# A decoder trunk's attention: three MLA pairs ahead of the diff pairs, and the bias built later

**Trace summary.** One profiled execution on the slowest core, in us unless ns is written; L12 is line 12 of the kernel. 1 busy time (PEld: TensorE's weight loads), 2 busy tenths in 40 slices (PEclk: granted clock), 3 DMA queues, 4 the chain that ended last, 5 costly groups with the idle time before them and its releaser, 6 DMA issues.

```text
span 1488.8 us, 20312 instructions
## 1 busy us (share of the span) xinstructions
PE 1363.4 (92%) x6604; PEld 1072.4 (72%) x6604; DVE 1121.9 (75%) x1560; ACT 889.7 (60%) x1355; POOL 18.7 (1%) x29
## 2 busy tenths in 40 slices
PE   3688987999997989859999999999999999999995
PEld 0666675777776767748878878788788787887883
DVE  6897764444445436578899899898998998998987
ACT  1544444333334546457777777777777777777774
POOL 0010000000000000000000000000000000000000
PEclk9898888999998987879999999999999999999997
DMA  9844543585852544209999899898998998998980
GB/s 361 309 170 169 232 193 127 198 319 211 332 173 97 213 157 174 85 31 347 335 359 343 338 347 355 336 341 337 357 343 339 343 355 339 337 364 328 348 307 28
DMA packets 57052, 401.14 MB, mean 269 GB/s; under 512 B 6448, under 2 KB 6832, under 8 KB 9776
## 3 DMA queue, kind: packets, MB, share of 16 engines
q1 hardware_dynamic: 56720, 399.52, 71.5%
q10 hardware_dynamic: 288, 1.05, 0.2%
HBM read 399.49 MB, written 1.05 MB: 269 GB/s over the span
## 4 chain that ended last, share of the span: by engine, by line
PE 74%; DVE 5%; issue 3%; ACT 2%; DVEq 0%; POOL 0%; ACTq 0%; POOLq 0%
PE bank L1271 22%; PE bank L1272 22%; PE bank L1273 21%; PE bank L1286 2%; PE bank L1483 2%; PE bank L1567 1%; DVE w_lo L450 1%; PE bank L1309 1%; PE bank L1358 1%; PE bank L1387 1%; ACT w_hi L444 1%; PE bank L1579 1%; PE bank L1580 1%; PE bank L1371 0%; ACT h L600 0%
## 5 line engine op out<-in xcount | busy, mean ns | idle before, releaser
L450 DVE TENSOR_TENSOR w_lo<-raw,w_hi 128x1024 fp32r<-128x1024 f32 (+2 forms) x666 | 769.2, 1207 | 115.5 <-ACT w_hi L444 115.3
L444 ACT ACTIVATE w_hi<-raw 128x1024 fp32r<-128x1024 f32 (+2 forms) x666 | 653.2, 1041 | 76.6 <-PE bank L1273 74.7
L1271 PE MATMUL bank<-w_hi,xg_hi 128*128 128x512 f32 x704 | 286.7, 407 | 4.1 <-DVE xg_lo L1212 4.1
L1272 PE MATMUL bank<-w_lo,xg_hi 128*128 128x512 f32 x704 | 279.6, 397 | 0.0
L1273 PE MATMUL bank<-w_hi,xg_lo 128*128 128x512 f32 x704 | 279.0, 396 | 0.0
L1271 PE MATMUL bank<-w_hi,TH 128*128 128x512 f32 (+2 forms) x440 | 171.5, 390 | 6.5 <-DVE w_lo L450 4.3
L1272 PE MATMUL bank<-w_lo,TH 128*128 128x512 f32 (+2 forms) x440 | 167.9, 382 | 0.0
L1273 PE MATMUL bank<-w_hi,TL 128*128 128x512 f32 (+2 forms) x440 | 167.7, 381 | 0.0
L1271 PEld LDWEIGHTS bank<-w_hi,xg_hi 128*128 128x128 f32 x704 | 132.9, 189 | 32.6 <-issue 4.3
L1273 PEld LDWEIGHTS bank<-w_hi,xg_lo 128*128 128x128 f32 x704 | 132.7, 189 | 31.8
L1272 PEld LDWEIGHTS bank<-w_lo,xg_hi 128*128 128x128 f32 x704 | 133.1, 189 | 28.0
(11 more groups left out here) (232 smaller groups left out, 1283.3 us busy)
## 6 DMA issues: line engine op xcount, KB each, us to landing
raw<-in_w_moe SPq DMA_DIRECT2D x266, 1024.0 KB, 4.8
raw<-in_w_static SPq DMA_DIRECT2D x103, 1024.0 KB, 5.0
raw<-in_w_static SPq DMA_DIRECT2D x8, 576.0 KB, 4.5
raw<-in_w_static SPq DMA_DIRECT2D x4, 768.0 KB, 16.9
x<-in_x SPq DMA_DIRECT2D x1, 1024.0 KB, 8.8
out<-xn SPq DMA_DIRECT2D x2, 512.0 KB, 2.7
gate_a<-in_b_ada ACTq DMA_DIRECT2D x1, 512.0 KB, 8.6
gate_f<-in_b_ada ACTq DMA_DIRECT2D x1, 512.0 KB, 11.9
```

What stands on the lines that cost most here:

```text
L444: nc.scalar.activation(w_hi[:, u.hi_slot, hs], raw[:, u.slot, cs], ACT.Copy).then_inc(hi_ready, 1)
L450: nc.vector.tensor_tensor(w_lo[:, u.slot, cs], raw[:, u.slot, cs], w_hi[:, u.hi_slot, hs].bitcast(F32), ALU.subtract).then_inc(lo_ready, 1)
L1271: nc.tensor.matmul(dst, hi, wh, start=first, stop=False)
L1272: nc.tensor.matmul(dst, hi, wl, start=False, stop=False)
```

**Old kernel.**

| what | value |
|---|---|
| time, median of 3 (lowest, highest) | 1493.85 us (1492.93, 1494.84) |
| profiled execution: its time, its span | 1490.63 us, 1488.8 us |
| busy share: TensorE, VectorE, ScalarE | 92%, 75%, 60% |
| 0 to 45 us: TensorE, VectorE, ScalarE busy | 15.60, 31.95, 7.29 us; DMA share 0.93 |
| 45 to 110 us | 53.05, 56.09, 33.20 us; DMA share 0.61 |
| 110 to 137 us | 20.03, 20.73, 10.32 us; DMA share 0.35 |
| 137 to 172 us | 31.20, 28.52, 16.17 us; DMA share 0.60 |
| 172 to 200 us | 25.91, 17.33, 17.64 us; DMA share 0.74 |
| granted TensorE clock in these five stretches | 0.94, 0.89, 0.78, 0.87, 0.87 |

**Computes.**

```python
D_MODEL = 1024; SEQ = 256; DEPTH = 2; Q_BLOCK = 128
DIFF_HEADS = 4; DIFF_QK_DIM = 64; MLA_HEADS = 8; MLA_NOPE_DIM = 64; MLA_ROPE_DIM = 32
N_BUCKETS = 32; MAX_EXACT = 16; MAX_DISTANCE = 128

def diff_attention(q, k, v, lam, positions, rel_bias):
    for i in range(s // Q_BLOCK):
        q0, q1 = i * Q_BLOCK, (i + 1) * Q_BLOCK
        dist = positions[:, q0:q1, None] - positions[:, None, :q1]
        bias = transpose(rel_bias[rel_bucket(dist)], (0, 3, 1, 2))
        logits = einsum('bqhmd,bkhmd->bhmqk', q[:, q0:q1], k[:, :q1]) * scale + bias[:, :, None]
        p = softmax(where(causal, logits, -inf))
        outs.append(einsum('bhqk,bkhd->bqhd', p[:, :, 0] - lam * p[:, :, 1], v[:, :q1]))

def mla_attention(q_nope, q_rope, k_nope, k_rope, v):   # same blocks, no bias
    logits = (q_nope . k_nope + q_rope . k_rope) * scale
    outs.append(softmax(where(causal, logits, -inf)) @ v)

for l in range(DEPTH):
    h = rms_norm(x, g_attn[l]) * (1 + sc_a) + sh_a          # sh, sc, gt from silu(c) @ w_ada[l] + b_ada[l]
    dq, dk, dv, mq, mkv = split(h @ w_in[l])
    q = rms_norm(mq) @ w_uq;  kv = rms_norm(mkv[:256]) @ w_ukv;  rope on q's and mkv's last parts
    x = x + (1 + gt_a) * (concat(rms_norm(o_diff), o_mla) @ w_o[l])
    h = rms_norm(x, g_ffn[l]) * (1 + sc_f) + sh_f
    x = x + (1 + gt_f) * (swiglu(h) if l % 2 == 0 else top-2-of-8 expert swiglu(h))
out = rms_norm(x, g_final)
```

**Modification.** Attention takes the pairs as MLA 0, 1, 2, diff 0, diff 1, MLA 3, in both layers. Seven bias steps are taken in the front instead of ten, none in the latents instead of eleven, and three in each attention step instead of one, until all are done. The bias of heads 0 and 1 is now due at step 6, that of heads 2 and 3 at step 10, as before. The squares of the first diff pair's output wait for step 9's output and stand at step 13 instead of step 9.

```diff
-BIAS_FRONT = 10
+BIAS_FRONT = 7
 BIAS_AT_UNIT = 1
-BIAS_IN_STEP = 1
+BIAS_IN_STEP = 3
 BIAS_SPLIT = 21
...
-        for kind, hp in (("diff", 0), ("mla", 0), ("mla", 1), ("mla", 2), ("diff", 1), ("mla", 3)):
+        for kind, hp in (("mla", 0), ("mla", 1), ("mla", 2), ("diff", 0), ("diff", 1), ("mla", 3)):
...
-                    if s == 9:
+                    if s == 13:
 
-                        act.wait_ge(o_ready, NS * l + 4)
+                        act.wait_ge(o_ready, NS * l + 10)
                         squares(("sub", l), head_squares(0), last=False)
...
-                        if (l, kind, hp, t, m) == (0, "diff", 1, 0, 0):
+                        if (l, kind, t, m) == (0, "diff", 0, 0):
 
-                            bias_more(BUCKETS)
-                            dve.wait_ge(dve_step, max(last_bias))
+                            bias_more(BUCKETS, *((BUCKETS - 1,) if hp == 0 else ()))
+                            dve.wait_ge(dve_step, max(last_bias[2 * hp:2 * hp + 2]))
...
                 split_fill(("ckv", l, 0), 4, 2)
-                bias_more(BUCKETS, BUCKETS - 1)
```

**Estimate beforehand.** VectorE was taken to limit layer 0 attention up to step 8: 23.3 us added there less 9.2 us won in front and latents put step 8 14.1 us later, for 1508.0 us, between 1500.0 and 1517.0 us.

**After the run.** New time over old: 1.011, so slower.

The changed kernel takes 1509.72 us (median of 4 runs, 1507.59 to 1510.62), the kernel before 1493.39 us beside it (1490.5 to 1494.84). The ratio is 1.011, with a 95% interval of 1.0091 to 1.0129: slower by about 16.4 us. The forecast was 1508.0 us, from 1500.0 to 1517.0 us.

A forecast was written before the change was run, and what follows sets the result against it.

The forecast's parts named there:

- the stretch from step 0 to step 8: Layer 0 attention: 24 buckets, 36.6 us instead of 10.8, less 2.5 us, make step 8 come 23.3 us later relative to step 0.
- idle time that closes and cheaper pairs: Layer 0 attention, steps 0 to 7: MLA pairs first close the idle time there, put at 2.5 us.
- four diff steps are replaced by cheaper ones: Layer 0 attention: taking the MLA pairs first swaps four diff steps for cheaper ones, part of the 2.5 us.
- most of what left the latents had been hidden there: Layer 0 latents: key copies also need the values' eviction and can start at 126.95 us, so only 2.0 us come off.
- 9.2 us won ahead of attention: Layer 0 front and latents: 7.2 us and 2.0 us come off the path, and attention gets it all.
- 7.2 us in the front: Layer 0 front: three buckets fewer end the first modulation's wait at about 38.3 us, 7.2 us off the path.
- the order of the pairs in layer 1: Layer 1 builds no bias and only swaps equal work; no time was given for it.
- nothing returns: Layer 0 attention, steps 8 and 9: each loses one bucket, but TensorE was the limit there, so no time is gained.
- The forecast's way to a faster kernel: Layer 0, steps 0 to 7: buckets fall into waits for TensorE at full clock, giving 1484.7 us; chance of faster 0.04.
- a lower clock could add some us: Layer 0, thinned stretch of attention: a lower granted clock could add some us; no chance of its own given.

**Why the prediction was right.**

The forecast was 1508.0 us, 14.1 us above the kernel before; measured were 1509.72 us, a ratio of 1.011 (1.0091 to 1.0129) or about 16.4 us. The forecast (ratio 1.0094) lies inside the interval, near its lower end. Its main steps held; smaller terms, of 0.4 to 2.4 us each, were off or left out, most of them towards too short a time.

**The main cause: bias steps went from a place where VectorE had slack to one where it had none.** The changed kernel does 24 bias steps of VectorE (a comparison and an add each) in attention's steps 0 to 7 instead of 8, and VectorE sets the length of these steps: it was busy for 21.76 of their 23.25 us before and for 44.98 of 46.11 us after. From step 0 to step 8 it took 23.25 us before and 46.11 us after. With the 24 bias steps of attention left out and done nowhere, the same stretch took 22.38 us and the kernel fell from a ratio of 1.011 to 0.9963. With five of them put back into the latents (11.0 us of work) the stretch took 35.09 us, 11.02 us less, and the ratio was 1.0053.

**Right: the stretch from step 0 to step 8.** The forecast took 25.8 us of added buckets (2.41 us for a four-head one, 1.35 us for a two-head one), less 2.5 us for idle time that closes and cheaper pairs: 23.3 us. It was 22.86 us. The forecast said that four diff steps are replaced by cheaper ones; in steps 0 to 7 it is two (four diff and four MLA steps before, two diff and six MLA steps after), but the size was about right. The order of the pairs gives most of the 2.5 us: with the order changed and the bias steps left where they were, the stretch was 21.09 us, 2.16 us shorter than before, and the kernel unchanged (1.0009, 0.9997 to 1.0021). VectorE's idle time in the stretch shrank only from 1.49 to 1.13 us.

**Right: most of what left the latents had been hidden there.** Eleven bias steps left this stage, 15.9 us of VectorE's work, and the forecast let 2.0 us come off, since the copies of the keys wait for the values' eviction too. It was 2.02 us: the activation ahead of the input groups came 6.83 us earlier and the copies 8.85 us. After the change VectorE sat idle for 13.83 us ahead of these copies. With five of the steps back there, the copies came no later.

**Right in mechanism, a little too large: 9.2 us won ahead of attention.** The term was made of 7.2 us in the front and 2.0 us in the latents. The front's modulation came 7.43 us earlier (forecast 7.2), but the activation behind it then waited for TensorE's transposes, and came 6.83 us earlier. The products that the modulation waits for took TensorE 1.71 us instead of 1.06 and ended at 38.04 us, so the front had little more to give: in the kernel without bias steps in attention, which also has seven in the front, VectorE waited 1.80 us for them. The copies were 8.85 us earlier, and attention's step 0 only 8.02 us: the transposes of the keys took TensorE 3.11 us instead of 2.19. Before and after:

```profile
135.10 2.19 PE L1309 MATMUL bank<-consts,kfull 128*96 128x128 f32 x16
126.24 3.11 PE L1308 MATMUL bank<-consts,kfull 128*96 128x128 f32 x16
```

The granted clock was 0.63 from 125 to 130 us after, and 0.94 from 135 to 140 us before. So 1.2 us of the term were not there. With ten bias steps in the front instead of seven, the rest as in the changed kernel, the modulation came 7.10 us later and the stretch from step 0 to step 8 was 7.26 us shorter, at a ratio of 1.0113 against 1.011. In that trace attention's step 0 came only 5.35 us later and the end of attention 3.45 us earlier, so for the front the exchange is even within the interval of the ratios (2.8 us to either side) and no closer.

**Missed, small: 1.8 us behind step 8, and the order of the pairs in layer 1, which was put at nothing.** From step 8 to the output's transposes the kernel took 42.31 us after and 40.53 us before. Of the two bias steps that steps 8 and 9 lose, the forecast said that nothing returns, and that held: with the new order the stretch took 40.82 us with these two in it and 40.77 us without (ten steps in the front). The 1.8 us are not the buckets' own either: with none in attention the same stretch took 42.20 us. They go with the moment at which the full clock came back. The two `w_ada` units of step 10 took TensorE 3.64 us in both kernels with 42 us, 2.53 us where the stretch took 41.54 us (five steps back in the latents), and 2.28 and 2.22 us in the two with 40.8 us. What sets that moment was not tried. In layer 1 attention, from the first scores to the same transposes, took 57.85 us after (567.00 to 624.85) and 57.05 us before (550.06 to 607.11); with the order alone it was 57.90 us. From these transposes to the end it was 881.7 us before and 883.2 to 883.5 us in all five kernels with the new order. So the order costs some 2.4 us there, by one trace of the kernel before, and gives about as much back in layer 0; where the 1.6 us behind attention arise was not tried.

**The rivals.** The forecast's way to a faster kernel, buckets that fall into waits for TensorE, is refuted: taking buckets out shortened steps 0 to 8 by their full length, 7.26 us for three in the front (7.2 us of work) and 11.02 us for five in the latents (11.0 us). Its other remark, that a lower clock could add some us, needs care: the granted clock of steps 0 to 8 did fall, from 1.00 to 0.66, but it did not set their length. VectorE was idle for 1.13 of the 46.11 us, so a faster TensorE could have saved no more than that, and TensorE was busy for 31.64 us even so. In the two kernels with fewer buckets the clock of the stretch was 0.73 and 0.76, and with all of them out TensorE was the limit (22.38 us busy in 22.38 us, clock 0.91). With the new order and the bias steps in their old places it was 1.00. So the low clock came with the buckets; it did not come with the order. The Trainium skill ("TensorE: Matmul & The Clock Gate", "What's actually happening") describes a gate that lets through half or all of the pulses, set by how busy the array has been. The trace shows these two levels: four score matmuls of 256 columns took 1.13 us at a granted clock of 1.00 (at 197.35 us) and 2.07 us at 0.50 (at 167.96 us).

That TensorE waited at all for work that was ready comes from the order within VectorE. In the changed kernel step 1's scores were written from 132.64 to 133.77 us and read at 138.92 us, after the three buckets that the program puts ahead of them. The Trainium skill ("DVE: scalar operands, raw-bit mode, write accounting and state across instructions", "Flops that outlive an instruction") calls VectorE's queue one in-order queue; the trace agrees, with these scores 5.15 us in line.

**What to carry to other kernels.**

Work that may be done early is moved by the slack of each place, not by its amount: here eleven bias steps, 15.9 us of VectorE's time, held the latents up by about 2.0 us, while in attention's steps 0 to 7 each costs its full length. Before such a move, look at what the engine's next instruction waits for: an idle time ended by another engine (13.83 us here) is room, a stretch in which the engine is busy for 21.76 of 23.25 us is none. A clock of TensorE that falls in such a stretch may come from the added work on the other engine, as here, and is then no cause of its own.

**What the runs showed of the hardware that was not expected.**

TensorE's granted clock goes to half in attention in every one of these kernels, also where TensorE had not waited. With no bias steps in attention it was busy for 5.00 of 5.00 us in each of these stretches:

```profile
145.00:150.00 5.00, 5.00 (x39) 3.68 (x37) 2.91 (x9) 3.32 (x11) 0.00 (x0) 1.00 1.00 421
150.00:155.00 5.00, 5.00 (x21) 4.05 (x22) 1.60 (x6) 1.36 (x5) 0.00 (x0) 0.56 0.96 398
155.00:160.00 5.00, 5.00 (x15) 3.19 (x15) 2.16 (x5) 1.36 (x5) 0.00 (x0) 0.50 0.00 0
```

The clock fell after the last of a row of `w_ada` units (146.35 to 147.42 us), when only scores, transposes, values and the modulation's small products were left, and came back at about 171 us, when the next two units had run from 167.36 us on. So a busy time of 100%, which counts how long instructions are under way, did not go with the full clock here. What these steps would gain from other work for TensorE was not tried.
